# Four instead of eight convolution weight tiles sent ahead of the first expert gathers

### What does this kernel compute?

```python
# layer 0: attention and pooling mixer, then experts; layer 1: convolution mixer, then experts
def short_conv_mixer(xm, w_in, conv_w, w_out):
    h = xm @ w_in                                  # w_in: 1024 x 3072 = the twelve tiles
    bg, cg, hv = h[..., :D_CONV], h[..., D_CONV:2 * D_CONV], h[..., 2 * D_CONV:]
    u = cg * hv
    up = jnp.pad(u, ((0, 0), (1, 1), (0, 0)))
    conv = up[:, 0:L] * conv_w[0] + up[:, 1:L + 1] * conv_w[1] + up[:, 2:L + 2] * conv_w[2]
    return (bg * conv) @ w_out

def chunk(xc):                                     # experts, per token: 8 heads x 16 = 128 of 16384
    q = (xc @ wq).reshape(PEER_CHUNK, PEER_HEADS, PEER_D_KEY)
    ...
    top, pos = lax.top_k(cand, PEER_TOPK)
    eid = jnp.take_along_axis(cid, pos, axis=-1).reshape(PEER_CHUNK, PEER_HEADS * PEER_TOPK)
    g = jax.nn.softmax(top, axis=-1).reshape(PEER_CHUNK, PEER_HEADS * PEER_TOPK)
    u = jnp.take(u_tab, eid, axis=0)
    a = jax.nn.gelu(jnp.einsum('cd,ced->ce', xc, u), approximate=False)
    coef = (g * a.astype(jnp.float32)).astype(xc.dtype)
    return jnp.einsum('ce,ced->cd', coef, jnp.take(v_tab, eid, axis=0))
```

### What was edited?

One constant: SyncE's wait for the 31st dot stands before the fifth convolution tile (index 4) instead of the ninth (index 8). The order of the transfers on SyncE's queue, the tiles and the arithmetic stay as they are.

```diff
 BESIDE = {"wq1": 1, "mod6": 1 + TPW}
-CIN_FIRST, CIN_EARLY = 2, 8
+CIN_FIRST, CIN_EARLY = 2, 4
 CIN_TILES = 3 * TPW
```

### What did one profiled run look like?

The page is one execution under the profiler, slowest core; times in us unless marked ns, Lnnn a source line. Parts: engine busy times, 40 slices in busy tenths (PEclk is TensorE's granted clock), DMA queues, the critical chain, the costliest instruction groups (busy, mean ns, idle before and its releaser), DMA issues.

```text
span 499.1 us, 5110 instructions; the slowest of 8 cores (490.7 to 499.1 us)
## 1 busy us (share of the span) xinstructions
PE 373.9 (75%) x1898; PEld 146.2 (29%) x1898; DVE 236.3 (47%) x511; ACT 91.4 (18%) x239; POOL 71.3 (14%) x95
## 2 busy tenths in 40 slices
PE   3768999999988886347876887559778366776773
PEld 1203375734472332111111211122355122222220
DVE  0324125879876245245536653220427566543442
ACT  3200110224320121003111311120014022111111
POOL 4000000000000003011333232000100423333330
PEclk9956886886557668555677566659889555555555
DMA  8999999999998999999999999999995799999993
GB/s 237 338 344 340 342 347 343 326 343 339 334 324 269 315 344 337 336 337 349 340 340 336 339 334 338 339 346 339 336 336 175 238 316 340 343 341 336 340 342 109
DMA packets 23101, 160.30 MB, mean 321 GB/s; under 512 B 2564, under 2 KB 2948, under 8 KB 4260
## 3 DMA queue, kind: packets, MB, share of 16 engines
q1 hardware_dynamic: 13428, 90.76, 54.2%
q0 software_dynamic: 9648, 69.21, 41.0%
HBM read 159.83 MB, written 0.13 MB: 321 GB/s over the span
## 4 chain that ended last, share of the span: by engine, by line
DMA 34%; PE 33%; issue 24%; DVE 4%; ACT 1%; SPq 1%; POOL 1%; POOLq 0%; ACTq 0%; DVEq 0%
DMA ring<-uv,index 26%; DMA ring<-mod_t 6%; PE PS L845 5%; PE PS L556 4%; PE PS L601 4%; DVE ring L1385 3%; DMA ring<-uv,halves 3%; PE PS L685 2%; PE PS L658 2%; PE PS L832 2%; PE PS L731 1%; PE PS L738 1%; PE PS L717 1%; PE PS L714 1%; PE PS L647 1%
## 5 line engine op out<-in xcount | busy, mean ns | idle before, releaser
L845 PE MATMUL PS<-ring,coef 128*32 128x256 f32 (+1 forms) x392 | 89.1, 724 | 76.5 <-ACT coef L1073 40.8
L1385 DVE CUSTOM_DVE_ANT_0 ring<-ring,PS 128x1024 f32<-128x1024 f32 x66 | 80.6, 1222 | 117.4 <-DMA ring<-uv,index 96.9
L497 POOL DMA_INDIRECT ring<-uv,index x65 | 61.3, 943 | 355.8 <-DVE index L1330 211.2
L1065 ACT ACTIVATE gelus<-dots 128x1 f32<-128x1 f32 x66 | 13.4, 203 | 189.3 <-DVE dots L1385 189.3
L845 PEld LDWEIGHTS PS<-ring,coef 128*32 128x32 f32 (+1 forms) x392 | 12.6, 138 | 119.7 <-ACT coef L1073 59.2
L832 PE MATMUL PS<-x_rows,pick_two 98*128 98x512 f32 x64 | 38.8, 710 | 3.6 <-DVE x_rows L1306 3.6
L524 PE MATMUL PS<-ring,scol 128*32 128x512 f32 (+1 forms) x192 | 27.3, 691 | 10.2 <-DMA ring<-mod_t 10.2
L832 PE MATMUL PS<-x_rows,pick_row 98*128 98x512 f32 x68 | 33.7, 591 | 0.0
L832 PEld LDWEIGHTS PS<-x_rows,pick_row 98*128 98x128 f32 x68 | 14.1, 258 | 43.6 <-issue 37.8
L832 PEld LDWEIGHTS PS<-x_rows,pick_two 98*128 98x128 f32 x64 | 16.2, 313 | 28.4 <-issue 23.5
L556 PE MATMUL PS<-big,xf 128*34 128x512 f32 (+1 forms) x128 | 19.3, 514 | 1.5 <-DVE xf L1302 1.5
(11 more groups left out here) (255 smaller groups left out, 430.4 us busy)
## 6 DMA issues: line engine op xcount, KB each, us to landing
ring<-mod_t SPq DMA_DIRECT2D x37, 1024.0 KB, 19.5
big<-cin_t SPq DMA_DIRECT2D x12, 1024.0 KB, 27.3
big<-mod_t SPq DMA_DIRECT2D x11, 1024.0 KB, 19.6
ring<-wout_t SPq DMA_DIRECT2D x4, 1024.0 KB, 9.0
ring<-wq_t SPq DMA_DIRECT2D x4, 1024.0 KB, 8.9
ring<-cout_t SPq DMA_DIRECT2D x4, 1024.0 KB, 25.4
big<-wq_t SPq DMA_DIRECT2D x4, 1024.0 KB, 22.0
ring<-win_t SPq DMA_DIRECT2D x3, 1024.0 KB, 32.6
```

Of the source, the lines that this page charges most:

```text
L497: g.indirect_dma_start(ring[slot][:], None, uv[layer], bass.IndirectOffsetOnAxis(ap=index[:, group, col:col + 1], axis=0))\
L845: ins = mm(PS[rows_ * h:rows_ * h + count, 2, 0:cols], band[:, NT - 1 - col:NT - 1 - col + count], ring[TOKEN_AT[n][0]][:, D + h * cols:D ...
L1065: ch(act(gelus[:, n:n + 1], dots[:, n:n + 1], ACT.Gelu))
L1385: v_.tensor_tensor_reduce(out=first, in0=first, in1=PS[:, b:b + 2, :].rearrange("p b t -> p (b t)"), scale=1.0, scalar=0.0, op0=ALU.mult, ...
```

### How long did it take before?

| what | value |
|---|---|
| median of the runs | 498.54 us |
| profiled execution | 500.87 us, span of the slowest core 499.1 us |
| spans of the eight cores | 490.7 to 499.1 us |
| moved by this core | 160.30 MB, mean 321 GB/s |
| TensorE matmuls busy | 373.9 us (75%) |
| VectorE busy | 236.3 us (47%) |
| chain that ended last | DMA 34%, TensorE 33%, issue 24% |
| convolution input tiles, issue to landing | 27.3 us median, 12 tiles of 1024 KB |

### What was predicted before the run?

The prediction took the kernel as bound by its transfers where the change acts, with a hole of 8.1 us before the second layer's gathers: 498.5 - 8.1 + 1.6 = 492.0 us, range 488.5 to 497.5 us.

### Did it help?

New time over old: 0.9886, so faster.

The changed kernel takes 494.4 us in the median (491.9 to 495.88) against 499.8 us of the kernel before in runs on the same chip. The ratio is 0.9886 with a 95% interval of 0.9863 to 0.9909: 1.1% or about 5.5 us less. The profiled execution has a span of 492.6 us instead of 499.1 us on its slowest core, again core 1, and its 160.30 MB are the same.

The account below looks back on a forecast made before the run.

Parts of the forecast that it names:

- The predicted mechanism: Ahead of layer 1's gathers: four tiles leave the queue before layer 0's gathers, last combine about 12 us earlier, hole shrinks.
- The ceiling: After layer 0: weight stream's end stays; TensorE waits for output weights, fifth modulation set, query weights; gain at most 8.1 us.
- The step that failed: Layer 1's scores: gathers can be chosen only after they end, near 374 to 377 us, 5 to 9 us earlier.
- the way to the scores: TensorE from last combine (about 313 instead of 325 us) to layer 1's scores, 5 to 9 us earlier, with tile waits.
- The wait for tiles: TensorE starts the convolution earlier, then waits for output weights, fifth modulation set and query weights in turn; no separate size.
- Two terms of the sum: Hole ahead of layer 1's gathers closed, 8.1 us; less 1 to 2 us for engines not full among early gathers.
- The named way to the other side: Engines empty before first gathers, waits keep TensorE's clock low, hole stays: about 504 us; slower by over 1% had 0.05.

### Why was the prediction nearly right, and which step failed?

The prediction was 492.0 us, faster, with a range of 488.5 to 497.5 us; 494.4 us was measured, against 499.8 us before.

**The main cause.** The predicted mechanism is the measured one. The transfers of this kernel are full almost throughout, except for a hole of 8 to 9 us ahead of layer 1's gathers: the weights had landed, but the chain from the last token of layer 0 to the choice of layer 1's experts was not through. This chain is TensorE's work up to the scores and then some 10 us of selection on VectorE. Sending four of the convolution's weight tiles behind layer 0's gathers, and no longer beside the first of them, ends layer 0's tokens 12.0 us earlier on the slowest core, so the chain begins earlier, the first gather of layer 1 comes 6.2 us earlier (381.51 us against 387.66 us) and the span is 6.5 us shorter. The mean idle time between 370 and 400 us falls from 8.8 to 2.8 us. Two runs show that this is the cause and not the quieter gathers as such. With half of the convolution's input product left out and no transfer moved, the kernel before fell by as much (ratio 0.9893 against 0.9886 of the change). With 2 MB of transfers after layer 0's gathers left out, its time fell by nothing that is clear of noise (ratio 0.9987, interval 0.9971 to 1.0003), although its DMA engines are some 95% busy.

**The ceiling.** The prediction said that the end of the weight stream does not move and that TensorE then waits for tiles: for the convolution's output weights, modulation set 5 and the query weights in turn. TensorE does wait, but of these almost only for set 5: 2.6 us in the mean of the cores, where there was no wait before. It waited for query weights on one core alone (0.8 us), and for the output weights on none. It also waited 2.7 us for modulation set 6, but behind the scores, on which the first gather does not depend. With the input product halved in the changed kernel as well, the wait for set 5 grew to 6.3 us, the mean span stayed (489.0 us against 488.8 us) and the time fell by only 0.4% (492.89 us, ratio 0.9842 to the kernel before, against 0.9886).

**The step that failed.** It was said that the second layer's scores must all be there before gathers can be chosen, and that they would end at 374 to 377 us, 5 to 9 us earlier. On the slowest core they ended at 378.7 us, only 3.7 us earlier, yet the first gather moved by 6.2 us. The selection that the first gathers need waits for the first half of the scores alone, which ended 6.1 us earlier (370.8 us against 377.0 us). In layer 1 a gather fetches 64 rows for each of two tokens, of four of the eight heads, and the first half of the scores is that of the first four heads. In the mean of the cores the first gather follows the end of this half by 10.7 us in both kernels. The DVE timeline of the changed kernel on that core, the start of the selection and the index that it gives:

```profile
370.93 0.30 DVE L1312 MAX8 sel_v<-PS 128x8 f32<-128x128 f32 x1 [7.53 <-PE PS L807]
...
381.06 0.18 DVE L1330 TENSOR_TENSOR index<-wide 128x16 uint32<-128x16 f32 x1
```

And of the kernel before:

```profile
377.08 0.30 DVE L1312 MAX8 sel_v<-PS 128x8 f32<-128x128 f32 x1 [6.08 <-PE PS L807]
...
387.21 0.17 DVE L1330 TENSOR_TENSOR index<-wide 128x16 uint32<-128x16 f32 x1
```

Both take 10.3 us from the start of the selection to the end of the index. The second half of the scores runs beside it, and what the low clock took from it cost the first gather nothing: the query product of that half took 3.52 us instead of 1.96 us, in a window whose granted clock was 0.50, the level of 1.2 GHz. The product before and after, and the window after:

```profile
377.90 1.96 PE L788 MATMUL PS<-big,xf 128*32 128x128 f32 x64
...
372.58 3.52 PE L788 MATMUL PS<-big,xf 128*32 128x128 f32 x64
...
370.00:375.00 5.00, 5.00 (x72) 3.64 (x68) 3.65 (x18) 1.01 (x1) 0.00 (x0) 0.50 1.01 344
```

**What the way to the scores had no term for.** The last combine was put 12 us earlier and the scores 5 to 9 us earlier, with waits for tiles as the difference. In the mean of the cores the last combine ended 11.2 us earlier and the first half of the scores 4.7 us earlier. Of the 6.5 us between them 2.7 us were waits; 3.8 us were matmuls that took longer. With six tiles sent ahead there was no wait up to these scores at all, and still 1.8 us were lost in this way. The wait for tiles was forecast; the slower matmuls were not, and they cost more. Why the clock is lower when this work starts earlier stays open.

**Two terms of the sum were mis-sized.** 8.1 us of hole were counted as closed; 6.9 us were on the slowest core, and 6.0 us in the mean of the cores between 370 and 400 us. And 1 to 2 us were taken off for engines that would be less full among the early gathers. In the changed kernel that did not happen: the idle time between 190 and 240 us is 0.6 us in the mean, as before (0.5 us). The two errors went against each other, so it is in part luck that the sum came near.

**The named way to the other side** was that the engines run empty around the first gathers. It was not reached with four tiles sent ahead but with two: there the engines were 0.79 and 0.68 busy in two windows of 5 us around the first gather of the slowest core, by which (0.21 + 0.32) x 5 = 2.6 us were lost, and the time was 497.39 us. The engines ran empty as was said there, one step further.

### What carries over to other kernels?

A prefetch that rides beside latency-bound work is not free even if its bytes must be moved anyway: here each queued tile delayed that work by about its own time (12.0 us for four on the slowest core). Look for the hole that the same engines show later, since its length bounds what closing it can bring, and for the landing that will be waited for once it has closed. Keep enough queued to cover the start of the gathers; here the best number lay between what crowds them (eight) and what starves the engines (two). Six and four are not told apart by these runs (ratios 0.9895 and 0.9886, with intervals that overlap).

The Trainium skill gives the same order of work on the page "Perfetto Trace Analysis", section "Optimization Strategy": find the gaps on the engine that should be saturated and what they wait for. This case agrees: the gap stood ahead of layer 1's gathers, these waited for the chain behind layer 0, and starting the chain sooner helped. The gap of 8.1 us was a bound that held, as the slowest core gained 6.5 us.

### What did the runs show that was not expected?

- Work taken from TensorE came back in part through its clock. With the input product halved in the kernel before, that product took 9.96 us for 48 matmuls on the slowest core, against 17.36 us for 96 on the slowest core before: 208 ns each instead of 181 ns. The changed kernel's slowest core took 214 ns for each of its 96, with nothing left out, so leaving out work is not the only way to such times. From 375 to 380 us the granted clock was 0.50 on the slowest core with the product halved, against 1.00 in the same window on the slowest core before. The product ended 5.8 us earlier in the mean, with a layer 0 that was 2.0 us later; the first gather of layer 1 came only 3.0 us earlier.
- The order in which the first gathers and the last tiles of modulation set 4 enter the queues differs from core to core and run to run: the first gather was issued between 179 and 195 us in the profiles. A core that chooses its gathers early delays the very tiles that TensorE needs before it can use them; with few tiles in reserve that cost one core 6.4 us.
